# A decoder layer on eight cores: own banks for the input projection, a new order of work, and squares on GpSimd

## What was changed

- The projection to the recurrence, X, leaves the rotation: it always uses the first pair of banks and a counter of its own, `l_xp`. Its two halves stand apart in TensorE's order, the first of tile `t + 2` ahead of the gates of tile `t + 1`. All other large results share the other two pairs.
- The scale of the input tiles, `rs`, and the gMLP's `gu` get more buffers (two and four). The GELU of UV no longer waits for the scaling of the block before.
- GpSimd squares the input tiles from the third on (VectorE does the first two).
- TensorE's, VectorE's and ScalarE's orders inside a step are rearranged, the keys and values of the memory are made in steps 2, 3, 6 and 7 (before in 1 and 2), and bank 6 or 7 is waited for apart.
- The loop ends one step sooner; the last blocks of the output projection stand between the first parts of attention. The loads of attention's tiles and of the weights are placed anew.

```diff
 def x_tile(t):                                          # GpSimd's queue
     if t >= 2:
-        e.wait_ge(l_u, lpos[("X", t - 2, 1)] + 1)
+        e.wait_ge(l_xp, 2 * (t - 2) + 2)
...
+def square(t):                                          # GpSimd
+    e.wait_ge(l_x[t % 2], 16 * (t // 2 + 1))
+    e.wait_ge(l_st, t)
+    e.tensor_tensor(out=flat(sq), in0=flat(xb[t % 2]), in1=flat(xb[t % 2]), op=ALU.mult).then_inc(l_sq, 1)
+for t in range(2, NS):
+    if t - 2 >= N_PRE:
+        square(t - 1)
+    x_tile(t)
+    if 3 <= t < N_PRE + 2:
+        square(t - 1)
...
 def unit(*u):                                           # TensorE
-    if n >= 3:
-        e.wait_ge(*lfree(lun[n - 3]))
-    return pair[n % 3]
+    if n >= 2:
+        e.wait_ge(*lfree(lun[n - 2]))
+    return pair[1 + n % 2]
...
+def project(t, h):
+    if 2 * t + h:
+        e.wait_ge(l_ev, 2 * t + h)
+    if h == 0:
+        e.wait_ge(l_x[t % 2], 16 * (t // 2 + 1))
+    proj2(pair[0], w_xr, t, h).then_inc(l_xp, 1)
...
 # TensorE's step
-for t in range(-1, NS + 1):
+for t in range(-1, NS):
+    if t + 1 < NS:
+        project(t + 1, 1)
...
     g_spatial(2 * j2)
-    g_spatial(2 * j2 + 1)
+    if t + 2 < NS:
+        project(t + 2, 0)
+    if N_PRE <= t + 1 < NS:
+        gate_in(t + 1)
+    gates(t + 1, 0)
+    g_spatial(2 * j2 + 1)
     o_out(2 * i)
-    o_pstat(2 * i)
-    gates(t + 1)
+    gates(t + 1, 1)
+    o_pstat(2 * i)
     o_out(2 * i + 1)
-    if t + 2 < NS:
-        project("X", w_xr, t + 2)
...
 def g_gelu(b):                                          # ScalarE
     if b >= 2:
-        e.wait_ge(g_yb, b - 1)
         e.wait_ge(g_ln, b - 1)
+    if b >= 4:
+        e.wait_ge(g_yb, b - 3)
-    A(gu[b % 2], p[:, 0:512], AF.Gelu_apprx_tanh, scale=r).then_inc(g_ge, 1)
+    A(gu[b % 4], p[:, 0:512], AF.Gelu_apprx_tanh, scale=r).then_inc(g_ge, 1)
...
 # ScalarE's step: g_gelu now ahead of the casts, g_yrstd and o_prstd between or behind the two tanh
     rstd(t + 2)
+    g_gelu(2 * j1)
+    g_gelu(2 * j1 + 1)
     cast(t + 1, 0)
     g_ysq(2 * j2)
+    tanh(t + 1, 0)
+    cast(t + 1, 1)
     g_ysq(2 * j2 + 1)
     g_yrstd(j2)
     o_evac(2 * i)
+    tanh(t + 1, 1)
     o_prstd(2 * i)
-    g_gelu(2 * j1)
-    g_gelu(2 * j1 + 1)
     o_gelu(t + 1 - N_PRE)
-    tanh(t + 1, 0)
-    cast(t + 1, 1)
-    tanh(t + 1, 1)
-    o_evac(2 * i + 1)
...
 # VectorE's step
-    square(t + 2)
-    input_gate(t)
-    evac(t + 1)
+    halo(t + 1)
+    evac(t + 1, 0)
+    g_moments(2 * j2)
+    g_moments(2 * j2 + 1)
+    input_gate(t)
+    evac(t + 1, 1)
...
 # TensorE, into attention
-e.wait_ge(k_ev, 4)
 e.wait_ge(l_ln, NS)
-e.wait_ge(o_ev, 2 * NMT)
-e.wait_ge(o_pl, NMT)
 a_pre(0)
+o_pstat(5)
+o_out(6)
+e.wait_ge(l_ev, 2 * NS)
 e.wait_ge(c_wq, 16)
 a_q(0, 0)
+o_pstat(6)
+o_out(7)
 a_pre(1)
...
 # GpSimd's queue, at the end of the mixer
-e.wait_ge(l_h, NS)
-e.wait_ge(o_yr, NS - N_PRE)
-e.dma_start(out=wgH[0], in_=rows(w_gate_d[:, 0:half])).then_inc(f_w[0], 16)
 e.wait_ge(h1s, 16 * NMT)
 e.dma_start(out=w_o[:, 0:4, :], in_=rows(w_o_d)[:, 0:4, :]).then_inc(c_wo, 16)
+e.dma_start(out=wgH[0], in_=rows(w_gate_d[:, 0:half])).then_inc(f_w[0], 16)
```

More of the change, by code:

```diff
@@ L169, in build_program @@
         w_out = ar.alloc([KC, D], BF16)
+        yg_off = ar.off
         yg = ar.alloc([4, SEG], BF16)
+        wus = ar.at(yg_off, [KC, 512], F32)
         assert ar.off <= A_BASE, ar.off
@@ L190, in build_program @@
         assert ar.off <= yn_off, (ar.off, yn_off)
[L191 to L195, removed]
+        yrn = ar.at(yn_off, [4, NT], BF16)
+        wkv, wgs = ar.at(aw_off + 16384, [KC, D], BF16), ar.at(aw_off + 16384, [KC, 512], F32)
+        gu = [ar.at(aw_off + 2048 * r, [512], F32) for r in range(2)] + [ar.at(yn_off + 2048 * r, [512], F32) for r in range(2)]
+        rs = [rs0, ar.at(aw_off + 14336, [NT], F32)]
         gv = [ar.at(aw_off + 4096 + 2048 * r, [512], F32) for r in range(2)]
@@ L283, in own, with kv @@
             return t - 1 - N_PRE if N_PRE < t <= NS else None
-        lun = [("X", 0, 0), ("X", 0, 1)]
+        def kv(t):
+            return {2: 0, 3: 1, 6: 2, 7: 3}.get(t)
+        lun = []
         for t in range(-1, NS + 1):
-            j = g1(t)
+            j, i = g1(t), own(t)
+            if j is not None:
+                lun += [("UV", 2 * j, 0), ("UV", 2 * j + 1, 0)]
+            if kv(t) is not None:
+                lun.append(("K", kv(t), 0))
             if N_PRE <= t + 1 < NS:
                 lun += [("GR", t + 1, 0), ("GR", t + 1, 1)]
[L291 to L299, removed]
+            if t + 1 < NS:
+                lun += [("R", t + 1, 0), ("I", t + 1, 0)]
             if i is not None:
@@ L363, in sync_prog @@
             e.dma_start(out=biasT[32:33, :], in_=blo[0:1, :]).then_inc(c_bld, 16)
+            e.wait_ge(l_x[1], 16)
             e.dma_start(out=mt, in_=rows(memT)).then_inc(k_x, 16)
+            e.dma_start(out=wus, in_=rows(w_in_d[:, 0:512])).then_inc(c_wus, 16)
             e.dma_start(out=wsf, in_=wsT_d).then_inc(c_wst, 16)
-            e.wait_ge(l_u, lpos[("K", 1, 0)] + 1)
-            e.dma_start(out=wus, in_=rows(w_in_d[:, 0:512])).then_inc(c_wus, 16)
             e.wait_ge(k_xn, KC)
@@ L376, in sync_prog @@
             e.wait_ge(c_wf, 32)
-            for n in range(2 * (NS - N_PRE)):
+            for n in range(NMT + 1):
                 if n:
@@ L381, in sync_prog @@
                     e.wait_ge(h1s, 16 * n)
-                e.dma_start(out=xres, in_=xsT[:, OWN0 + n * NM:OWN0 + (n + 1) * NM].rearrange(
-                    "(k p) n -> p k n", p=128)).then_inc(o_x, 16)
-            e.wait_ge(l_h, NS)
-            e.wait_ge(o_yr, NS - N_PRE)
[L386 to L390, removed]
+                if n < NMT:
+                    e.dma_start(out=xres, in_=xsT[:, OWN0 + n * NM:OWN0 + (n + 1) * NM].rearrange(
+                        "(k p) n -> p k n", p=128)).then_inc(o_x, 16)
+                if n == NMT - 3:
+                    e.wait_ge(l_xp, 2 * NS)
+                    e.wait_ge(l_u, lpos[("GR", NS - 1, 1)] + 1)
+                    e.dma_start(out=xa[0], in_=colblk(h1d, 0, NM)).then_inc(a_x[0], 16)
+                    e.dma_start(out=xa[1], in_=colblk(h1d, 1, NM)).then_inc(a_x[1], 16)
+                if n == NMT - 1:
+                    e.wait_ge(l_h, NS)
+                    e.wait_ge(o_yr, NS - N_PRE)
+                    e.dma_start(out=xa[2], in_=colblk(h1d, 2, NM)).then_inc(a_x[2], 16)
+                    e.dma_start(out=xa[3], in_=colblk(h1d, 3, NM)).then_inc(a_x[3], 16)
             for i in range(NMT):
@@ new lines, in pool_prog @@
+            for t in range(2, NS):
[4 more added lines that the diff above has]
+                    square(t - 1)
+                if t == 3:
+                    e.dma_start(out=wkv, in_=rows(w_kv_d[:, 0:1024])).then_inc(c_wk, 16)
+                if t == 4:
+                    e.wait_ge(k_xn, KC)
+                    xg_tile(0)
+                if t == 6:
+                    e.wait_ge(l_u, lpos[("K", 1, 0)] + 1)
+                    e.dma_start(out=wkv, in_=rows(w_kv_d[:, 1024:2048])).then_inc(c_wvv, 16)
+                if 5 <= t < 12:
+                    xg_tile(t - 4)
@@ L470, in pool_prog @@
+            square(NS - 1)
+            e.wait_ge(l_u, lpos[("UV", 15, 0)] + 1)
+            e.dma_start(out=w_out, in_=rows(w_out_d)).then_inc(c_wout, 16)
             e.wait_ge(g_te, 8)
+            e.wait_ge(l_ev, 2 * NS)
+            e.wait_ge(l_gev, 2 * (NS - N_PRE))
             e.dma_start(out=w_q, in_=rows(w_q_d)).then_inc(c_wq, 16)
@@ L501, in unit, with single, proj2, gate_in @@
                 assert lun[n] == u, (lun[n], u)
-                if n >= 3:
-                    e.wait_ge(*lfree(lun[n - 3]))
-                return pair[n % 3]
[L506 to L512, removed]
+                if n >= 2:
+                    e.wait_ge(*lfree(lun[n - 2]))
+                return pair[1 + n % 2]
+            held = {}
+            def single(bank, semaphore, value):
+                if bank in held:
+                    e.wait_ge(*held[bank])
+                held[bank] = (semaphore, value)
             def stat(t):
                 e.wait_ge(l_sq, t + 1)
-                if t:
-                    e.wait_ge(l_ln, t)
+                single(6, l_ln, t + 1)
                 group(6, NT, [(ones1024, sq[:, k, :]) for k in range(KC)]).then_inc(l_st, 1)
-            def project(kind, w_, t):
+            def proj2(p, w_, t, h):
+                for j in range(2):
+                    c = 2 * h + j
+                    for k in range(KC):
+                        ins = e.matmul(p[:, j * NT:(j + 1) * NT], lhsT=w_[:, k, c * 128:(c + 1) * 128],
+                                       rhs=xb[t % 2][:, k, :], start=(k == 0), stop=(k == KC - 1))
+                return ins
+            def project(t, h):
[4 more added lines that the diff above has]
+                proj2(pair[0], w_xr, t, h).then_inc(l_xp, 1)
+            def gate_in(t):
+                e.wait_ge(c_wf, 32)
```

(194 more changed lines are left out.)

186 lines of the change are left out of this document (61 added, 125 removed).

## The program it belongs to

```python
def token_mixer(h, ...):
    z = h @ w_in
    zu, zv, xr, gr = jnp.split(z, [G_WIDTH, 2 * G_WIDTH, 2 * G_WIDTH + R_WIDTH], axis=-1)
    y_g = gmlp_group(zu, zv, ln_v_g, ln_v_b, w_s, b_s)      # gelu(zu) * (w_s @ layer_norm(gelu(zv)) + b_s)
    y_r = rglru_group(xr, gr, conv_w, conv_b, w_a, b_a, w_x, b_x, lam)
    y = jnp.concatenate([rms_norm(y_g, g_out_gmlp), rms_norm(y_r, g_out_lru)], axis=-1)
    return y @ w_out

def rglru_group(xr, gr, ...):
    xc = causal_dwconv(xr, conv_w, conv_b)                  # 4 taps
    r, i = sigmoid(xc @ w_a + b_a), sigmoid(xc @ w_x + b_x) # by heads of 64
    log_a = -8.0 * r * softplus(-lam)
    a, mult = exp(log_a), sqrt(-expm1(2.0 * log_a))
    h = scan(h * a + mult * i * xc)
    return gelu(gr) * h

def reference(x, mem, ...):
    h = x
    h = h + rms_norm(token_mixer(rms_norm(h, n_pre_mix), ...), n_post_mix)
    h = h + rms_norm(mem_cross_attention(rms_norm(h, n_pre_x), rms_norm(mem, n_mem), ...), n_post_x)
    h = h + rms_norm(swiglu(rms_norm(h, n_pre_ffn), ...), n_post_ffn)
    return h
```

## Where the time went without the edit

| of the kernel before | |
|---|---|
| median of three runs | 1589.06 us |
| the profiled execution | 1588.64 us |
| its span, slowest core | 1587.1 us |
| TensorE (PE) busy | 1172.3 us (74%) |
| VectorE (DVE) busy | 761.7 us (48%) |
| ScalarE (ACT) busy | 744.1 us (47%) |
| GpSimd (POOL) busy | 39.7 us (3%) |
| VectorE's squares of the input tiles, 128x4096 bf16 | 16, 2.286 us each |

### Its profile

The page is one execution under the profiler, slowest core; times in us unless marked ns, Lnnn a source line. Parts: engine busy times, 40 slices in busy tenths (PEclk is TensorE's granted clock), DMA queues, the critical chain, the costliest instruction groups (busy, mean ns, idle before and its releaser), DMA issues.

```text
span 1587.1 us, 21601 instructions; the slowest of 8 cores (1567.1 to 1587.1 us)
## 1 busy us (share of the span) xinstructions
PE 1172.3 (74%) x8185; PEld 800.0 (50%) x8185; DVE 761.7 (48%) x983; ACT 744.1 (47%) x1091; POOL 39.7 (3%) x56
## 2 busy tenths in 40 slices
PE   0776685675556746585542688887999999999996
PEld 0232122222122312342432577765888888888885
DVE  1586887656576557448341356562231231231231
ACT  0567675565455555556632466654333333333332
POOL 2100000000000000000000000000000000000000
PEclk9777677776677756776766799998999999999998
DMA  8777534431332152322376893237210110110100
GB/s 135 97 92 130 133 40 44 63 37 11 33 40 27 13 68 27 53 54 80 80 141 174 179 173 115 70 107 131 69 54 1 54 54 1 54 54 1 54 28 27
DMA packets 93688, 111.10 MB, mean 70 GB/s; under 512 B 1937, under 2 KB 77073, under 8 KB 93586
## 3 DMA queue, kind: packets, MB, share of 16 engines
q0 software_dynamic: 37568, 49.03, 24.1%
q1 hardware_dynamic: 56018, 60.69, 12.4%
HBM read 133.56 MB, written 25.17 MB: 100 GB/s over the span
## 4 chain that ended last, share of the span: by engine, by line
PE 62%; ACT 10%; DVE 10%; issue 9%; DMA 8%; DVEq 0%; POOL 0%; ACTq 0%; SPq 0%; POOLq 0%
PE pmem L874 10%; PE pmem L856 9%; PE pmem L859 9%; PE pmem L526 9%; ACT mem L901 9%; PE pmem L744 3%; PE pmem L599 3%; DVE mem L1272 3%; PE pmem L550 3%; PE pmem L552 3%; PE pmem L788 3%; PE pmem L492 3%; DVE mem L1280 3%; DVE mem L1351 2%; DMA h1d<-mem 2%
## 5 line engine op out<-in xcount | busy, mean ns | idle before, releaser
L901 ACT ACTIVATE mem<-pmem 128x512 f32<-128x512 f32 (+6 forms) x306 | 237.9, 791 | 366.4 <-PE pmem L859 191.0
L1280 DVE SCALAR_TENSOR_TENSOR mem<-mem 128x512 f32<-128x512 f32 (+3 forms) x392 | 254.7, 717 | 236.4 <-ACT mem L901 225.8
L901 ACT ACTIVATE mem<-mem 128x512 f32<-128x512 f32 (+7 forms) x352 | 311.5, 920 | 115.3 <-DVE mem L1272 36.6
L1272 DVE TENSOR_TENSOR mem<-mem 128x1024 f32<-128x1024 f32 (+5 forms) x142 | 204.6, 1487 | 175.9 <-ACT mem L901 74.0
L901 ACT ACTIVATE mem<-pmem,mem 128x256 f32<-128x256 f32 (+1 forms) x288 | 124.1, 505 | 228.7 <-PE pmem L874 107.5
L550 PE MATMUL pmem<-mem 33*128 33x512 bf16 x128 | 76.5, 598 | 179.9 <-ACT mem L901 179.9
L1272 DVE TENSOR_TENSOR mem<-mem,pmem 128x512 bf16<-128x512 f32 (+1 forms) x104 | 70.7, 687 | 285.2 <-ACT mem L901 248.0
L856 PE MATMUL pmem<-mem 128*128 128x256 bf16 x1408 | 182.5, 273 | 2.5 <-DVE mem L1272 2.5
L859 PE MATMUL pmem<-mem 128*128 128x256 bf16 x1408 | 182.5, 273 | 0.0
L526 PE MATMUL pmem<-mem 128*128 128x512 bf16 x640 | 162.7, 419 | 0.0
L874 PE MATMUL pmem<-mem 128*128 128x256 bf16 x1408 | 156.2, 273 | 0.0
(11 more groups left out here) (78 smaller groups left out, 838.8 us busy)
## 6 DMA issues: line engine op xcount, KB each, us to landing
mem<-xsT POOLq DMA_DIRECT2D x16, 1024.0 KB, 16.7
mem<-w_in SPq DMA_DIRECT2D x4, 2048.0 KB, 16.9
mem<-xsT SPq DMA_DIRECT2D x8, 1024.0 KB, 8.6
h1d<-mem SPq DMA_DIRECT2D x8, 1024.0 KB, 4.9
mem<-h1d SPq DMA_DIRECT2D x8, 1024.0 KB, 8.6
h2d<-mem SPq DMA_DIRECT2D x8, 1024.0 KB, 4.2
mem<-h2d SPq DMA_DIRECT2D x8, 1024.0 KB, 5.2
outT<-mem SPq DMA_DIRECT2D x8, 1024.0 KB, 4.2
```

The costliest lines, as they stand in the source:

```text
L901: return e.activation(out=out, in_=in_, func=func, **kw)
L1272: return e.tensor_tensor(out=out, in0=a, in1=b, op=op)
L1280: return e.scalar_tensor_tensor(out=out, in0=a, scalar=s, in1=b, op0=op0, op1=op1)
```

## Measured

Change in run time: +0.45%.

The change made no useful difference: 1598.13 us in the median of 20 runs, against 1587.52 us of before, also 20. That ratio is 1.0045 (95% interval 1.0023 to 1.0067), so the changed kernel is slower by about 7 us.

What follows compares the result with a forecast made beforehand. The prediction held that no engine is full in the mixer and a chain of waits sets the step. Its terms, 85 + 20 + 30 - 15 = 120 us, gave 1469 us, 8 times in 10 between 1420 and 1540.

Steps and rivals of the forecast that it cites:

- 15 us for them: In the mixer, the cost set against the gains for squaring input tiles on GpSimd: 15 us.
- hold VectorE off meanwhile: Rival: slow GpSimd squares cost VectorE 12 us in each of 14 steps, 168 us lost, giving 1622 us; chance 5%.
- gMLP steps: Mixer's gMLP steps: two links of the wait chain cut, 39 to 40 us a step from 50.2, 85 us gained.
- end of the mixer: Residual stores before attention: one more made inside the loop, attention's first parts run meanwhile; 30 us gained.
- Own steps: Mixer's three own steps: the X projection leaves the chain of waits, 20 us gained.
- no gate weights load beside them: Mixer's end: gate weights no longer load beside the last residual stores; part of the 30 us gain.
- Plain steps: Mixer's plain steps, ahead of the gMLP steps: should gain little; no figure in the sum.

## Looking back

### Why the prediction was wrong

**The main cause.** The change was forecast at 1469 us and took 1598.13 (before: 1587.52), because the squares of 14 input tiles on GpSimd cost 94 us. With them alone put back on VectorE the changed kernel took 1503.15 us, 0.9451 of before. All the rest of the change is worth 5.5%, and the squares used it up. The prediction had set 15 us for them, without a row behind the figure; that is the step that failed, by a factor of six. It had half of the mechanism as its rival, at 5%, "hold VectorE off meanwhile", with 12 us in each of 14 steps; the other half it did not have.

The cost has two parts, both shown.

- *The hold.* While GpSimd squares a tile, 7.03 us, a VectorE instruction that meets it stands: the clamp took 8.32 us and not 1.22, four scans 11.31 and not 4.81. Shape by shape, VectorE's instructions took 82 us longer in the change than with the squares back on VectorE. Six spare squares that nobody read, put on GpSimd in a kernel whose own squares are all on VectorE, made it 33 us slower (1504.39 to 1537.35), 5.5 us each. The Trainium skill's page "SBUF — State Buffer", section "SBUF: two separate sides", says that the port pair which the two engines share is an exclusive lock and does not split its bandwidth; the trace agrees, since the clamp got longer by 7.1 us, the whole of the other's instruction. Of the price of a square itself, the Trainium skill's "GPSIMD Engine Reference" ("Performance versus the Vector engine") has about twice VectorE's time for float32; here, for bf16, it was 7.03 us against 2.29, three times.
- *The queue.* GpSimd also issues loads, and its instructions run in their order: a square stood 40.18 us behind a load's wait. In six gMLP steps the load of a gMLP tile stood in front of the square; it waits for UV (the projection to the gMLP group) of the same step, and TensorE sums the squares right behind UV. So these steps gained a serial piece of some 9 us (two issues and a square); TensorE waited for squares 91.2 us in all in the first 600 us. With that load moved one place back, and the squares left on GpSimd, that wait fell to 30.8 us and the kernel took 1562.67 and 1566.01 us: some 30 us less than the change. The prediction did not look at the order of GpSimd's queue.

How the 94 us divide is not exact, as the two overlap: about 30 us went with the load moved alone, about 60 more with the squares back on VectorE. For the hold alone, 14 squares at 5.5 us would be 77 us, an estimate from the spare squares; it is on the high side, since two of the 14 (at 273.33 and 322.38 us) ran while VectorE was idle. Something else came with the squares: TensorE was granted a lower clock (mean 0.827, and 0.865 with the squares back on VectorE), and its same 8185 matmuls were busy for 1197.9 us and not 1165.6. How much of these 32 us lies on the path no run here separates from the two waits.

**The other terms**, judged on the kernel with the squares on VectorE, since there they stand alone. The marks are VectorE's scan, which stands once in each step: scan 4 to scan 12 are the eight gMLP steps, scan 12 to scan 15 the three own steps. Of the some 129 us between the forecast and the measured time the squares are 79, the end of the mixer 48, the gMLP steps 30 and the feed-forward part 2; own and plain steps, better than forecast, give back 30.

- *gMLP steps, 10 to 11 us less in each of 8, 85 in all.* The mechanism was right, the sum too large: the eight gMLP steps (scan 4 to scan 12) took 55.3 us less, 403.5 before and 348.2 after. A clean step came down to 40.3 us (386.22 to 426.53 us in the trace), near the 39 to 40 of the forecast, and 50.2 us for a step of before was right in the mean (403.5 for eight). But only three of the eight are such clean steps. Two now carry the memory's values, which the change had moved there, and took 46.0 and 46.6 us; the last three took 44.5, 48.0 and 42.2 us, and why stays open. The prediction took the best step for all eight.
- *Own steps, 20 us.* Right in sign and too small: the three own steps (scan 12 to scan 15) took 42.3 us less, 138.8 for 181.1. Here more left the chain than the one projection that the prediction counted; which of the reordered pieces gave the rest was not taken apart.
- *The end of the mixer, 30 us gained.* Wrong in sign: scan 15 to the feed-forward part took 28.5 us more in the change and 18.0 more with the squares on VectorE. Attention's first output projection came no sooner after scan 15 than before (105.0 us, before 105.4). One half of the forecast was right: attention's first parts do run meanwhile, so that from the last store of the residual to that projection it took 28.0 us and not 58.2. But that store came 76.9 us after scan 15 and not 47.2. Four blocks are now stored behind scan 15 and not three, and the reload of attention's first tile (9.82 us in the chain of waits) stands ahead of the second of them, since TensorE begins attention before it goes on with that block. The last part of `w_o`, attention's output weights, is loaded only behind the last store, and TensorE waits 17.1 us for it. And attention then took 201.6 us and not 183.3, because all four loads of gate and up weights now fall into it, before three. With one of them moved back ahead of the last stores attention took 184.2 us, but the output projection began 120.7 us after scan 15 and not 105.0: the sum stayed (1503.82 us, and 1503.15 without the move). The prediction counted "no gate weights load beside them" as a gain and did not ask where the loads would go. The 10 us more of the change as made lie in the same chain (its last store comes 87.6 us after scan 15, and that reload takes 15.72 us); why is not shown.
- *Plain steps, little.* Right: 8.1 us less up to scan 4 with the squares on VectorE. As made, 7.6 us more, where the clamp is held.

### What to carry to other kernels

An engine that is idle for 97% of the time is no free place for work: ask what it shares with the engine that is to be relieved, and price the hold by the whole length of the instruction moved (a spare square took 7.2 us of VectorE's time, and 5.5 of them reached the end). In a queue that also issues loads, put down for each instruction what the ones ahead of it wait for. And when a load is taken out of one stage, find the stage that it lands in before booking the gain.

### What the runs showed of the hardware

- VectorE's float32 clamp of 128x2048, with one tensor input, was held as the scans and the centerings with two are: 8.32 us beside a GpSimd square, 1.22 without (scans 11.31 and 4.81, two centerings 8.63 and 1.41). Length did not matter: a copy of 128x4 beside the square at 647.96 us took 6.73 us, 0.17 without. The clamp's record begins 0.20 us ahead of the square's (103.12 and 103.32 us), and yet it was the clamp that waited.
- The hold goes both ways. A GpSimd square begun at 224.17 us, amid VectorE's last taps and product, took 11.31 us and not 7.03; VectorE's product ended 4.4 us after that start, and the scan that followed was held in its turn.
- Between two GpSimd halves one VectorE instruction got in: the pair lasted 9.23 us (8.06 where VectorE was mostly free), and VectorE's 2.28 us square took 6.14 and ended inside it.
- A 1 MB store of attention that took 4.7 us with three of the four weight loads held back took 26.3 us beside all four of them, 28.1 us where it met those three later, and 16.4 us (before) and 19.0 us where one of the four had been loaded earlier.
